# Expert weights in six chunks of up to 512 columns in place of eleven of 256

## The chip, the core and the metric

The kernel runs on one core of a Trainium2 chip. The metric is the device time of the whole program in microseconds, as the median of several executions. The core has five engines that run their own instruction streams and wait for each other by semaphores: TensorE (PE; its weight loads are shown as PEld), VectorE (DVE), ScalarE (ACT), GpSimd (POOL) and SyncE (SP), which here only issues DMAs. The DMAs are carried out by 16 DMA engines that all queues share.

## The reference

One layer of a hybrid encoder for two request groups (`x_prompt`, `x_sample`) of 512 tokens each with 16 meta tokens ahead, width 1024, all in float32. The part before the experts is a projection, differential attention, a bidirectional mLSTM and an output projection. The change touches only the last part, the expert-choice SwiGLU, where each of 16 experts picks 66 tokens of each group:

```python
def _expert_choice_moe(h, w_router, w_gate, w_up, w_down):
    xt = h.reshape(T, D)
    aff = jax.nn.softmax((xt @ w_router).astype(jnp.float32), axis=-1)
    gate, idx = lax.top_k(aff.T, cap)                      # cap = 66
    def expert(args):
        ids, wg, wu, wd = args                             # wg, wu: 1024 x 2816, wd: 2816 x 1024
        xg = xt[ids]
        return (jax.nn.silu(xg @ wg) * (xg @ wu)) @ wd
    ye = lax.map(expert, (idx, w_gate, w_up, w_down))      # 16 experts
    ye = ye * gate[..., None].astype(ye.dtype)
    return jnp.zeros((T, D), h.dtype).at[idx.reshape(-1)].add(ye.reshape(-1, D))
```

An expert has 34.6 MB of weights (three matrices of 1024 x 2816 floats), and all 16 have 554 MB, which pass through the on-chip memory once.

## The kernel before

The kernel has five stages, each a block of one stream per engine; the end of a block is a barrier at which all engines wait for the last one. Stage 4 (`project_out`) makes the output projection, the second norm and the router's affinities. Stage 5 (`experts`) first ranks the affinities (nine rounds of `max`, `match_replace` and `max_index` on VectorE), then fetches the rows of expert 0 by an indirect DMA from GpSimd (`fetch`, L1668), and then runs the experts. Expert 0 and expert 15 are written out; experts 1 to 14 are a loop on each engine (`per_expert`), so that every engine branches back 13 times.

An expert is worked through in 22 steps `m`, one for each 128 columns of w_gate and w_up. The matrices are float32, split into a high part (`whi`, ScalarE, L1785) and a rest in bf16 (`wlo`, VectorE, L1845). The split of step m+2 runs beside step m (`ahead`). In step m TensorE does `up` (16 matmuls with `whi`, L1719, and 16 with `wlo`, L1723), then `down` of step m-1 (8 matmuls with `wd`, which the trace counts as 16 records, L1735). Steps 2 to 5 also transpose the outputs of the expert before (L1747), steps 10 to 12 the rows of the expert to come (L1708). At the end of an expert there are two `down` one after the other.

The weights come by DMAs that SyncE issues in a fixed order. A group is 256 columns of w_gate and of w_up (two DMAs of 1 MB, L1289, tiles `wgu`, three slots of 16 KB a partition; a row in memory is 256 floats, 1 KB) and 256 rows of w_down (one DMA of 1 MB, L1292, tiles `wd`, four slots of 8 KB a partition; rows of 4 KB). There are eleven groups an expert. SyncE waits before each load until the slot's last user is done: `lo_ready` for `wgu`, `d_done` for `wd`.

At the end of stage 4, behind the stores of the last rows (L1360, L1366), SyncE issues `wd` of group 0, `wgu` and `wd` of group 1, `wgu` and `wd` of group 2 (L1292, L1289; `wgu` of group 0 was loaded early in the stage), and only then reaches the barrier (L1348). Group 3 and what follows are issued in stage 5, and `wgu` of group 3 waits for `wlo` of step 1.

Of the kernel before, what the change touches and what calls it, by code (L numbers as in the profile page):

```python
# [2 lines left out]

# [39 lines left out]
G = 2  # L43
T = N_META + SEQ
TZ = N_META + G * SEQ
D = 1024
KD = D // P
# [11 lines left out]
CAP = 2 * T // N_EXP  # L59
FF = 2816  # L60
# [38 lines left out]
A_S = A_W + 2 * KD * 512 * 4  # L99
A_Q = A_S + 23744  # L100
# [4 lines left out]
A_END = A_QK + 2 * HEADS * G * T * 4  # L105
NW = 6
A_WO = A_Q + 2 * KD * 256 * 4
A_MOE = A_HT


class Map:
# [3 lines left out]
        self.nc, self.base, self.at, self.end = nc, base, at, end  # L115

    def __call__(self, name, shape, dt=F32):
        n = 4
        for s in shape[1:]:
            n *= s  # L120
        assert self.at + n <= self.end, (name, self.at + n, self.end)
        t = self.nc.alloc_sbuf_tensor_at(name, shape, dt, offset=self.base + self.at)
        self.at += (n + 31) // 32 * 32
        return t
# [1136 lines left out]


NGU, ND = 3, 4


def weight_groups(nc, e):

    ring = Map(nc, e["base"], A_Q, A_END)  # L1270
    gu = [ring(f"wgu{i}", [P, 2, KD, 256]) for i in range(NGU)]
    down = [ring(f"wd{i}", [P, 2, D]) for i in range(ND)]
    whi = [ring(f"whi{i}", [P, 2, KD, P], F32R) for i in range(2)]
    return gu, down, whi


def gu_slot(j):

    return j % NGU


def load_group(eng, e, rings, loaded, expert, j, part):


    gu, down = rings[0][gu_slot(j)], rings[1][j % ND]
    if "gu" in part:
        for i, w in enumerate((e["w_gate"], e["w_up"])):
            src = w[0, bass.ds(expert, 1), :, 256 * j:256 * (j + 1)].rearrange("o (k p) f -> (o p) k f", p=P)
            eng.dma_start(gu[:, i], src).then_inc(loaded[gu_slot(j)], 16)  # L1289
    if "d" in part:  # L1290
        src = e["w_down"][0, bass.ds(expert, 1), 256 * j:256 * (j + 1), :].rearrange("o (c p) d -> (o p) c d", p=P)
        eng.dma_start(down[:], src).then_inc(loaded[NGU + j % ND], 16)  # L1292


def project_out(nc, e):

    ident, eps, mixT, mix_lo, late = (e[k] for k in "ident eps mixT mix_lo late".split())
    banks, base, sem, rings, loaded = e["banks"], e["base"], e["sem"], e["rings"], e["loaded"]
    AFF = e["AFF"]
    tiles = Map(nc, base, A_W, A_S)  # L1300
# [5 lines left out]
    xnT = [late(f"xnT{i}", [P, KD, P]) for i in range(2)]  # L1306
    wo, wo_lo, wo_loaded = (e[k] for k in "wo wo_lo wo_loaded".split())
    parts = Map(nc, base, A_WO, A_QK)
    wo_hi = parts("wo_hi", [P, KD, D], F32R)
    mix_hi = parts("mix_hi", [P, KD, G * T], F32R)  # L1310
    wr = parts("wr", [P, KD, N_EXP])
    logits = [parts(f"logits{i}", [N_EXP, P]) for i in range(2)]
    sx = parts("sx", [P, 2, 2])
    ex = parts("ex", [P, 2, 2, N_EXP])
    mx = parts("mx", [P, 2, 2, 4])

    chunks = [(None, 0)] + [(g, c) for g in range(G) for c in range(1, NC5)]
    rows = [2 * N_META] + [P] * (NZ - 1)
# [25 lines left out]
    def loads(i):  # L1344

        return 16 * (i // 2 + 1 + (1 if i % 2 == 0 else 0))

    with nc.Block() as block:  # L1348

        @block.sync  # L1350
        def _(sp):
            for i in range(2):
                for r, src in x_rows(i):
                    sp.dma_start(x[i][r, :], src).then_inc(x_loaded[i], 16)
            sp.dma_start(wr[:], e["w_router"].rearrange("o (k p) n -> (o p) k n", p=P)).then_inc(wr_loaded, 16)
            load_group(sp, e, rings, loaded, 0, 0, "gu")
            for i in range(NZ):
                sp.wait_ge(x2_ready, i + 1)
                for r, d in dram_rows(i):
                    sp.dma_start(e["out"][d, :], x2[i % 2][r, :]).then_inc(x2_stored[i % 2], 16)  # L1360
                if i + 2 < NZ:
                    for r, src in x_rows(i + 2):
                        sp.dma_start(x[i % 2][r, :], src).then_inc(x_loaded[i % 2], 16)
                sp.wait_ge(xn_ready, i + 1)
                for r, d in dram_rows(i):
                    sp.dma_start(e["xn_rows"][d, :], xn[i % 2][r, :]).then_inc(xn_stored[i % 2], 16)  # L1366

            for j in range(3):
                load_group(sp, e, rings, loaded, 0, j, "d" if j == 0 else "gu d")
            for i in range(2):  # L1370
                last = NZ - 1 - (NZ - 1 - i) % 2
                sp.wait_ge(x2_stored[i], loads(last))
                sp.wait_ge(xn_stored[i], loads(last))
# [179 lines left out]
def experts(nc, e):  # L1553
# [8 lines left out]
    ident = e["ident"]  # L1562
    AFF, rings, loaded, out, xn_rows = (e[k] for k in "AFF rings loaded out xn_rows".split())
    banks, base, sem = e["banks"], e["base"], e["sem"]
    wgu, wdown, whi = rings
    tiles = Map(nc, base, A_MOE, A_S)
    C2 = G * CAP
    RANKS = (CAP + 7) // 8 * 8
    JG = FF // 256
    M = FF // P  # L1570
    PER_BANK = 3
    wlo = [tiles(f"wlo{i}", [P, 2, KD, P], BF16) for i in range(2)]
    xg = tiles("xg", [CAP, G, D])
    xT = tiles("xT", [P, KD, C2])
    xx = tiles("xx", [P, KD, 2 * C2], F32R)
    xb = tiles("xb", [P, KD, C2], BF16)
    low = [tiles(f"low{i}", [P, 2, C2]) for i in range(2)]
    gu = [tiles(f"gu{i}", [P, 2, C2]) for i in range(2)]
# [17 lines left out]
    hi_ready, lo_ready, gu_done, low_ready, sum_ready, sil_ready, hid_ready, d_done = (  # L1596
        sem(s) for s in "hi_ready lo_ready gu_done low_ready sum_ready sil_ready hid_ready d_done".split())
# [5 lines left out]
    OUT_STEPS = {2: 0, 3: 1, 4: 2, 5: 3}  # L1603
    ROW_STEPS = {10: range(0, 3), 11: range(3, 6), 12: range(6, 8)}
    TURN = 7
    EARLY = JG % NGU

    def y_tile(k):

        at = (k % PER_BANK) * C2  # L1610
        return banks(4 + k // PER_BANK)[:, at:at + C2]

    def last_user(slots, ex, j):

        if j >= slots:
            return JG * ex + j - slots
        if isinstance(ex, int) and ex == 0:
            return None
        return JG * (ex - 1) + max(i for i in range(JG) if i % slots == j)

    def uses(slots, ex, j):

        return len(range(j % slots, JG, slots)) * ex + j // slots + 1

    def per_expert(eng, body):

        body(0, True, False)
        with eng.Fori(1, N_EXP - 1) as ex:
            body(ex, False, False)
        body(N_EXP - 1, False, True)  # L1630
# [7 lines left out]
    with nc.Block() as block:  # L1638

        @block.sync  # L1640
        def _(sp):
            def load_gu(ex, j):
                before = last_user(NGU, ex, j)
                sp.wait_ge(lo_ready, 2 * before + 2)
                load_group(sp, e, rings, loaded, ex, j, "gu")

            def body(ex, first, last):
                for j in range(3 if first else 0, JG):  # L1650
                    if j != EARLY:
                        load_gu(ex, j)
                    before = last_user(ND, ex, j)
                    if before is not None:
                        sp.wait_ge(d_done, 2 * before + 2)
                    load_group(sp, e, rings, loaded, ex, j, "d")
                    if j == JG - 1 and not last:
                        load_gu(ex + 1, EARLY)

            per_expert(sp, body)  # L1660
            sp.wait_ge(added, 32 * N_EXP)

# [26 lines left out]
        def _(pe):  # L1689
            for c in range(NC5):  # L1690
                at = PT + CCOL[c]
# [35 lines left out]
            def down(ex, m):  # L1727

                j, c = divmod(m, 2)
                if c == 0:  # L1730
                    pe.wait_ge(loaded[NGU + j % ND], 16 * uses(ND, ex, j))
# [44 lines left out]
        def _(act):  # L1776
            act.preload_act_table_set("silu_and_others")

            def split_high(ex, m):
                j, c = divmod(m, 2)  # L1780
                if c == 0:
                    act.wait_ge(loaded[gu_slot(j)], 32 * uses(NGU, ex, j))
                if not (isinstance(ex, int) and ex == 0 and m < 2):
                    act.wait_ge(gu_done, M * ex + m - 1)
                nc.scalar.activation(whi[m % 2][:], wgu[gu_slot(j)][:, :, :, c * P:(c + 1) * P], ACT.Copy).then_inc(hi_ready, 1)  # L1785

            def split_rows(ex, first):

# [49 lines left out]
        def _(dve):  # L1838
            step = chained(dve, e["dve_step"])

            def split_low(ex, m):

                j, c = divmod(m, 2)
                dve.wait_ge(hi_ready, M * ex + m + 1)
                nc.vector.tensor_tensor(wlo[m % 2][:], wgu[gu_slot(j)][:, :, :, c * P:(c + 1) * P], whi[m % 2][:].bitcast(F32),  # L1845
                                        ALU.subtract).then_inc(lo_ready, 1)

            dve.wait_ge(aT_done, 1)
# [2 lines left out]
            for r in range(RANKS // 8):  # L1851
                a, b, at = work[r % 2], work[(r + 1) % 2], slice(8 * r, 8 * r + 8)
# [94 lines left out]
```

## Time and profile before

| | |
|---|---|
| median of 3 runs | 2787.26 us (2785.95 to 2791.68) |
| profiled execution, first to last instruction (its span, the one time shown of it) | 2782.5 us |
| stage 5 begins, after the barrier | 899.8 us |
| first `up` of expert 0 | 943.46 us |
| an expert of the loop, first `up` to first `up` | 113.2 to 115.6 us |
| TensorE busy | 92% of the span |
| DMA engines in the experts, share busy | 0.9 and more in most slices |
| mean granted TensorE clock | 0.951 |

Times are microseconds from the first instruction. In a timeline a row is: start, how long, engine, line, operation, what is written from what, shapes, how many, and in brackets the idle time of the engine just before with what ended it. `SPq` is a DMA being issued by SyncE: its duration is that of the issue, not of the transfer, and "to landing" is from the start of the issue until the data are there. In the views of stretches PEclk is the granted TensorE clock (1.00 is full), then the DMA share and GB/s.

### The profile page before, as it was taken

How to read it: one execution, taken by the hardware profiler on the slowest of the kernel's cores; microseconds unless marked ns; L12 is line 12 of the kernel's file. 1: busy time of each engine (PE TensorE's matmuls, PEld its weight loads, DVE VectorE, ACT ScalarE, POOL GpSimd, SP SyncE). 2: the span in 40 equal slices, each digit the busy share in tenths (PEclk: the TensorE clock that was granted, in tenths of full speed). 3: DMA queues.
4: the chain of work that ended last, by engine and by line, in shares of the span. 5: the costliest groups of instructions: out<-in, count | busy, mean ns of one | idle time of the engine just before them, and what ended most of it. 6: DMA issues, size and time to landing. Idle time of an engine off the chain costs nothing.

```text
span 2782.5 us, 52629 instructions
## 1 busy us (share of the span) xinstructions
PE 2568.6 (92%) x21830; PEld 2363.0 (85%) x21830; DVE 1533.8 (55%) x2167; ACT 1275.9 (46%) x1979; POOL 296.5 (11%) x174
## 2 busy tenths in 40 slices
PE   7999978989797499999999999999999999999997
PEld 5777867857576499999999999999999999999997
DVE  4610138848833566565655656556565565565663
ACT  6311225744422245555545555454545455455453
POOL 3221111111220101011010110101101011010100
PEclk9999987978899699999999999999999999999998
DMA  3122110020234499998999989999899999998994
GB/s 114 50 77 74 60 33 1 1 62 1 99 113 167 149 317 331 308 330 289 332 298 310 333 285 335 295 305 330 289 337 299 304 319 300 339 302 298 323 338 130
DMA packets 447726, 624.39 MB, mean 224 GB/s; under 512 B 15669, under 2 KB 380309, under 8 KB 447509
## 3 DMA queue, kind: packets, MB, share of 16 engines
q1 hardware_dynamic: 439844, 602.79, 64.7%
q0 software_dynamic: 7664, 18.25, 3.2%
q8 instruction: 191, 3.13, 0.5%
q14 instruction: 27, 0.21, 0.0%
HBM read 597.23 MB, written 23.69 MB: 223 GB/s over the span
## 4 chain that ended last, share of the span: by engine, by line
PE 48%; issue 5%; DVE 5%; DMA 5%; ACT 3%; POOL 0%; SPq 0%; POOLq 0%; ACTq 0%; DVEq 0%
PE ps L1719 20%; PE ps L1735 16%; PE ps L1723 10%; DVE wlo L1845 4%; DMA wgu<-in_w_up 4%; ACT whi L1785 2%; PE ps L1747 1%; PE ps L1708 1%; ACT xx L1792 1%; ACT xb L1793 1%; ACT sil L1821 0%; DMA xg<-xn_rows,take 0%; DMA out_rows<-yr,give 0%; ACT low L1810 0%; DVE vals L1853 0%
## 5 line engine op out<-in xcount | busy, mean ns | idle before, releaser
L1719 PE MATMUL ps<-xx,whi 128*128 128x264 f32 x5632 | 793.0, 295 | 67.4 <-issue 62.6
L1845 DVE TENSOR_TENSOR wlo<-wgu,whi 128x2048 bf16<-128x2048 f32 x352 | 804.4, 2285 | 22.7 <-ACT whi L1785 22.7
L1719 PEld LDWEIGHTS ps<-xx,whi 128*128 128x128 f32 x5632 | 727.5, 194 | 73.4 <-issue 65.3
L1735 PE MATMUL ps<-hid,wd 128*128 128x132 f32 x5632 | 708.0, 279 | 0.3
L1785 ACT ACTIVATE whi<-wgu 128x2048 fp32r<-128x2048 f32 x352 | 669.8, 1903 | 4.1 <-DMA wgu<-in_w_up 4.1
L1735 PEld LDWEIGHTS ps<-hid,wd 128*128 128x128 f32 x5632 | 660.2, 190 | 2.3 <-DVE hid L1895 0.8
L1810 ACT ACTIVATE low<-ps 128x264 f32<-128x264 f32 x352 | 137.5, 391 | 876.9 <-PE ps L1723 876.9
L1723 PE MATMUL ps<-xb,wlo 128*128 128x132 bf16 x5632 | 397.9, 223 | 0.0
L1895 DVE TENSOR_TENSOR hid<-sil,gu 128x132 f32<-128x132 f32 x352 | 104.5, 297 | 519.0 <-ACT sil L1821 513.0
L1723 PEld LDWEIGHTS ps<-xb,wlo 128*128 128x128 bf16 x5632 | 335.1, 98 | 17.2
L1893 DVE TENSOR_TENSOR gu<-ps,low 128x264 f32<-128x264 f32 x352 | 152.1, 432 | 198.0 <-ACT low L1810 197.9
L1677 POOL DMA_INDIRECT out_rows<-yr,give x32 | 71.1, 2223 | 1688.5 <-ACT yr L1801 1683.6
L444 PE MATMUL ps<-w_hi,h_hi 128*128 128x512 f32 (+1 forms) x360 | 144.6, 402 | 4.3 <-POOL w_lo L314 4.3
L444 PE MATMUL ps<-w_lo,h_hi 128*128 128x512 f32 (+1 forms) x360 | 141.8, 394 | 0.0
L444 PE MATMUL ps<-w_hi,h_lo 128*128 128x512 f32 (+1 forms) x360 | 141.8, 394 | 0.0
L1821 ACT ACTIVATE sil<-gu 128x132 f32<-128x132 f32 x336 | 102.2, 304 | 4.8 <-DVE gu L1893 4.8
L444 PEld LDWEIGHTS ps<-w_hi,h_hi 128*128 128x128 f32 (+1 forms) x360 | 64.1, 178 | 25.3 <-POOL w_lo L314 8.3
L837 ACT ACTIVATE prob<-ps,nmax 128x528 f32<-128x528 f32 (+1 forms) x80 | 55.2, 693 | 61.5 <-DVE nmax L934 61.4
L314 POOL TENSOR_TENSOR w_lo<-w,w_hi 128x1024 fp32r<-128x1024 f32 x24 | 57.9, 2424 | 218.3 <-ACT w_hi L522 218.2
L444 PEld LDWEIGHTS ps<-w_hi,h_lo 128*128 128x128 f32 (+1 forms) x360 | 64.1, 178 | 20.1 <-issue 0.6
L1070 PEld LDWEIGHTS ps<-MV,pw 128*128 128x128 f32 (+3 forms) x480 | 59.8, 182 | 24.0 <-issue 18.1
L444 PEld LDWEIGHTS ps<-w_lo,h_hi 128*128 128x128 f32 (+1 forms) x360 | 64.2, 178 | 17.0 <-issue 0.3
(222 smaller groups left out, 2346.5 us busy)
## 6 DMA issues: line engine op xcount, KB each, us to landing
wgu<-in_w_gate SPq DMA_DIRECT2D x176, 1024.0 KB, 6.9
wgu<-in_w_up SPq DMA_DIRECT2D x176, 1024.0 KB, 9.5
wd<-in_w_down SPq DMA_DIRECT2D x176, 1024.0 KB, 10.9
w<-in_w_in SPq DMA_DIRECT2D x28, 512.0 KB, 4.9
zv_rows<-qn SPq DMA_DIRECT2D x24, 256.0 KB, 2.0
wo<-in_w_out SPq DMA_DIRECT2D x8, 512.0 KB, 7.7
out_rows<-x SPq DMA_DIRECT2D x8, 512.0 KB, 2.9
xn_rows<-xn SPq DMA_DIRECT2D x8, 512.0 KB, 2.6
```

Source lines behind the costliest of these rows:

```text
L444: mm = pe.matmul(banks(4 + i % 3, ZROWS[c])[:, 0:512], h, w, start=(k == 0 and i3 == 0), stop=(k == KD - 1 and i3 == 2))
L1070: mm = pe.matmul(banks(SUMS[n % 2], R)[:, d * (HD + 1):(d + 1) * (HD + 1)], pw[u % 2][d][0:CROWS[s], s, t:t + R], MV[0:CROWS[s], zc(g, s), ...
L1677: nc.gpsimd.indirect_dma_start(out, bass.IndirectOffsetOnAxis(ap=give[:, g, :], axis=0), yr[:, g, :], None, compute_op=ALU.add).then_inc(a ...
L1719: pe.matmul(banks(b + i)[:, 0:2 * C2], whi[m % 2][:, i, k], xx[:, k], start=(k == 0), stop=False, skip_group_check=True)
L1723: mm = pe.matmul(banks(b + i)[:, 0:C2], wlo[m % 2][:, i, k], xb[:, k], start=False, stop=(k == KD - 1), skip_group_check=True)
L1735: mm = pe.matmul(y_tile(k), wdown[j % ND][:, c, k * P:(k + 1) * P], hid[m % 2][:], start=(m == 0 and k % PER_BANK == 0), stop=(m == M - 1) ...
L1785: nc.scalar.activation(whi[m % 2][:], wgu[gu_slot(j)][:, :, :, c * P:(c + 1) * P], ACT.Copy).then_inc(hi_ready, 1)
L1810: nc.scalar.activation(low[m % 2][:], src[:, :, C2:2 * C2], ACT.Copy).then_inc(low_ready, 1)
L1821: nc.scalar.activation(sil[m % 2][:], gu[m % 2][:, 0], ACT.Silu).then_inc(sil_ready, 1)
L1845: nc.vector.tensor_tensor(wlo[m % 2][:], wgu[gu_slot(j)][:, :, :, c * P:(c + 1) * P], whi[m % 2][:].bitcast(F32), ALU.subtract).then_inc(l ...
L1893: nc.vector.tensor_tensor(gu[m % 2][:], src[:, :, 0:C2], low[m % 2][:], ALU.add).then_inc(sum_ready, 1)
L1895: nc.vector.tensor_tensor(hid[m % 2][:], sil[m % 2][:], gu[m % 2][:, 1], ALU.mult).then_inc(hid_ready, 1)
```

## The change

Per expert, w_gate and w_up come in six chunks, the first of 256 columns and five of 512. A chunk of 512 columns is two DMAs of 2 MB, whose rows in memory are 2 KB. The chunks use three slots of 32 KB a partition; the first chunk has a tile of its own (`wgu_narrow`), which lies over the first slot. `w_down` still comes in eleven loads of 1 MB; one of its four slots (`wd3`) and `whi` move to where stage 4 still has other data, and `xg`, `xx`, `wo_hi` and the router's small tiles move too. `wd` of group 3 is issued first thing in stage 5.

```diff
+CHUNKS = ((0, 2), (2, 4), (6, 4), (10, 4), (14, 4), (18, 4))
...
+    narrow = Map(nc, e["base"], A_GU, A_END)("wgu_narrow", [P, 2, KD, 256])
+    wide = [ring(f"wgu{i}", [P, 2, KD, 512]) for i in range(NGU)]
+    down = [ring(f"wd{i}", [P, 2, D]) for i in range(ND - 1)]
...
+def load_chunk(eng, e, rings, loaded, expert, c):
+    first, n = CHUNKS[c]
+    dst = chunk_tile(rings, c)
+    for i, w in enumerate((e["w_gate"], e["w_up"])):
+        src = w[0, bass.ds(expert, 1), :, P * first:P * (first + n)].rearrange("o (k p) f -> (o p) k f", p=P)
+        eng.dma_start(dst[:, i], src).then_inc(loaded[gu_slot(c)], 16)
...
 project_out, SyncE:
-            for j in range(3):
-                load_group(sp, e, rings, loaded, 0, j, "d" if j == 0 else "gu d")
+            load_down(sp, e, rings, loaded, 0, 0)
+            for j in (1, 2):
+                load_chunk(sp, e, rings, loaded, 0, j)
+                load_down(sp, e, rings, loaded, 0, j)
...
 experts, SyncE:
+            def chunk(ex, c):
+                past, owner = (ex, c - NGU) if c >= NGU else (ex - 1, c + NGU)
+                sp.wait_ge(lo_ready, M * past + sum(CHUNKS[owner]))
+                load_chunk(sp, e, rings, loaded, ex, c)
...
             def body(ex, first, last):
-                for j in range(3 if first else 0, JG):
-                    if j != EARLY:
-                        load_gu(ex, j)
...
+                chunk(ex, 3)
+                down(ex, 4)
+                chunk(ex, 4)
+                down(ex, 5)
+                down(ex, 6)
+                chunk(ex, 5)
+                down(ex, 7)
+                down(ex, 8)
+                if not last:
+                    chunk(ex + 1, 0)
+                down(ex, 9)
+                down(ex, 10)
+                if not last:
+                    chunk(ex + 1, 1)
+                    down(ex + 1, 3)
+                    down(ex + 1, 0)
+                    chunk(ex + 1, 2)
+                    down(ex + 1, 1)
+                    down(ex + 1, 2)
```

The streams of the other engines keep their instructions and their order; ScalarE waits for a load six times an expert in place of eleven.

What SyncE issues at the end of stage 4 and the start of stage 5, before the change (the second unconditional branch is the first row of stage 5):

```order
L1292 DMA wd_7509<-in_w_down 128x2x1024
L1289 DMA wgu_7507<-in_w_gate 128x8x256
L1289 DMA wgu_7507<-in_w_up 128x8x256
L1292 DMA wd_7510<-in_w_down 128x2x1024
L1289 DMA wgu_7508<-in_w_gate 128x8x256
L1289 DMA wgu_7508<-in_w_up 128x8x256
L1292 DMA wd_7511<-in_w_down 128x2x1024
L1348 UNCONDITIONAL_BRANCH
L1640 UNCONDITIONAL_BRANCH
L1289 DMA wgu_7506<-in_w_gate 128x8x256
```

and after it:

```order
L1279 DMA wd_7510<-in_w_down 128x2x1024
L1273 DMA wgu_7508<-in_w_gate 128x8x512
L1273 DMA wgu_7508<-in_w_up 128x8x512
L1279 DMA wd_7511<-in_w_down 128x2x1024
L1273 DMA wgu_7509<-in_w_gate 128x8x512
L1273 DMA wgu_7509<-in_w_up 128x8x512
L1279 DMA wd_7512<-in_w_down 128x2x1024
L1335 UNCONDITIONAL_BRANCH
L1629 UNCONDITIONAL_BRANCH
L1279 DMA wd_7513<-in_w_down 128x2x1024
L1273 DMA wgu_7507<-in_w_gate 128x8x512
```

The same seven DMAs stand ahead of the barrier, but four of them carry 2 MB in place of 1 MB, so 11 MB in place of 7 MB; the load of `wd` of group 3 moved ahead of the next `wgu`.

## Rows read from the trace of the kernel before

**Rows 1.** The page: busy by engine; costliest groups (busy, mean ns | idle, releaser).
```profile
PE 2568.6 (92%) x21830; PEld 2363.0 (85%) x21830; DVE 1533.8 (55%) x2167; ACT 1275.9 (46%) x1979; POOL 296.5 (11%) x174
...
L1719 PE MATMUL ps<-xx,whi 128*128 128x264 f32 x5632 | 793.0, 295 | 67.4 <-issue 62.6
L1845 DVE TENSOR_TENSOR wlo<-wgu,whi 128x2048 bf16<-128x2048 f32 x352 | 804.4, 2285 | 22.7 <-ACT whi L1785 22.7
...
L1785 ACT ACTIVATE whi<-wgu 128x2048 fp32r<-128x2048 f32 x352 | 669.8, 1903 | 4.1 <-DMA wgu<-in_w_up 4.1
```
**Rows 2.** Who TensorE waited for in 950 to 2740 us: total, times, longest.
```profile
PE ps L1719 <- issue: 62.6, 13, 4.9
PE ps L1719 <- DVE wlo L1845: 1.1, 2, 0.7
```
**Rows 3.** Timeline of TensorE at the ends of experts 0, 1 and 2.
```profile
1051.38 2.22 PE L1719 MATMUL ps<-xx,whi 128*128 128x264 f32 x16
...
1164.58 3.88 PE L1719 MATMUL ps<-xx,whi 128*128 128x264 f32 x16 [4.91 <-issue]
...
1262.95 2.19 PE L1719 MATMUL ps<-xx,whi 128*128 128x264 f32 x16
...
1267.70 2.18 PE L1719 MATMUL ps<-xx,whi 128*128 128x264 f32 x16
...
1279.37 3.88 PE L1719 MATMUL ps<-xx,whi 128*128 128x264 f32 x16 [4.83 <-issue]
```
**Rows 4.** Timeline of ScalarE, its longest wait for a load.
```profile
1612.35 1.91 ACT L1785 ACTIVATE whi<-wgu 128x2048 fp32r<-128x2048 f32 x1 [0.58 <-DMA wgu<-in_w_up]
```
**Rows 5.** Timeline of SyncE's issues ahead of the barrier, then first rows behind it.
```profile
884.61 0.44 SPq L1292 DMA_DIRECT2D wd<-in_w_down  x1
...
886.96 3.79 SPq L1292 DMA_DIRECT2D wd<-in_w_down  x1
890.79 0.67 SPq L1289 DMA_DIRECT2D wgu<-in_w_gate  x1
891.50 3.99 SPq L1289 DMA_DIRECT2D wgu<-in_w_up  x1
895.53 3.63 SPq L1292 DMA_DIRECT2D wd<-in_w_down  x1
899.76 1.28 ACT L1777 ACT_TABLE_LOAD   x1 [6.93 <-PEq L1348]
...
899.80 1.15 PE L1692 MATMUL ps<-ident,AFF 16*32 16x16 f32 x5 [7.58 <-PEq L1348]
```
**Rows 6.** DMA issues within 884 to 896 us: count, size, us to landing.
```profile
wd<-in_w_down SPq DMA_DIRECT2D x1, 1024.0 KB, 6.0
...
wd<-in_w_down SPq DMA_DIRECT2D x1, 1024.0 KB, 12.2
wgu<-in_w_gate SPq DMA_DIRECT2D x1, 1024.0 KB, 11.4
```
**Rows 7.** Stretches: busy by engine, then PEclk, DMA share, GB/s.
```profile
893.00:895.00 2.00, 0.00 (x0) 0.00 (x0) 0.26 (x2) 0.00 (x0) 0.00 (x0) 1.00 1.10 348
904.50:906.50 2.00, 0.00 (x0) 0.00 (x0) 1.93 (x6) 0.27 (x1) 0.00 (x0) 0.50 1.01 402
907.00:926.00 19.00, 0.31 (x2) 0.18 (x2) 18.11 (x38) 0.00 (x0) 3.58 (x1) 0.50 0.00 1
931.00:936.00 5.00, 0.00 (x0) 0.00 (x0) 0.00 (x0) 0.00 (x0) 0.00 (x0) 0.50 1.09 254
1160.00:1162.00 2.00, 0.00 (x0) 0.00 (x0) 1.00 (x1) 1.96 (x3) 0.00 (x0) 1.00 1.02 397
```
**Rows 8.** The loads of `w_out` (L1027), eight of 512 KB, in stage 3.
```profile
L1027 SPq DMA_DIRECT2D wo<-in_w_out x8: 362/442/905, 727.8 to 731.3; - x8
...
DMA to landing us min/median/max: 3.4/7.7/10.2
```
**Rows 9.** The chain of waits, 880 to 960 us, around the fetch of rows.
```profile
921.93 0.18 DVE take L1868
...
927.69 8.92 DMA xg<-xn_rows,take
...
943.46 3.78 PE ps L1719 x16
```
**Rows 10.** Timeline: SyncE beside that fetch.
```profile
926.52 0.37 SPq L1289 DMA_DIRECT2D wgu<-in_w_gate  x1
926.94 0.58 SPq L1289 DMA_DIRECT2D wgu<-in_w_up  x1
```
**Rows 11.** Timeline and line view: the fetch of rows for expert 3.
```profile
1204.67 0.96 POOL L1668 DMA_INDIRECT xg<-xn_rows,take  x1 [0.31 <-issue]
...
DMA to landing us min/median/max: 10.1/10.7/11.3
...
L1708 PE MATMUL ps<-ident,xg x16: 222/225/228, 1219.2 to 1229.7; 66*128 66x66 f32 x16
```

More of the change, by code:

```diff
@@ L117, in __call__ @@
     def __call__(self, name, shape, dt=F32):
-        n = 4
+        n = 2 if dt == BF16 else 4
         for s in shape[1:]:
@@ L1263, with gu_slot, chunk_tile, load_down @@
 NGU, ND = 3, 4
+A_GU = A_Q - 4096
+CHUNKS = ((0, 2), (2, 4), (6, 4), (10, 4), (14, 4), (18, 4))
 def weight_groups(nc, e):
[L1270 to L1292, printed above, removed]
+    ring = Map(nc, e["base"], A_GU, A_END)
+    narrow = Map(nc, e["base"], A_GU, A_END)("wgu_narrow", [P, 2, KD, 256])
+    wide = [ring(f"wgu{i}", [P, 2, KD, 512]) for i in range(NGU)]
+    down = [ring(f"wd{i}", [P, 2, D]) for i in range(ND - 1)]
+    low_part = Map(nc, e["base"], A_MOE, A_S)
+    down.append(low_part(f"wd{ND - 1}", [P, 2, D]))
+    return narrow, wide, down, low_part
+def gu_slot(c):
+    return c % NGU
+def chunk_tile(rings, c):
+    return rings[0] if c == 0 else rings[1][gu_slot(c)]
+def load_chunk(eng, e, rings, loaded, expert, c):
[4 more added lines that the diff above has]
+        eng.dma_start(dst[:, i], src).then_inc(loaded[gu_slot(c)], 16)
+def load_down(eng, e, rings, loaded, expert, j):
+    src = e["w_down"][0, bass.ds(expert, 1), 256 * j:256 * (j + 1), :].rearrange("o (c p) d -> (o p) c d", p=P)
+    eng.dma_start(rings[2][j % ND][:], src).then_inc(loaded[NGU + j % ND], 16)
 def project_out(nc, e):
@@ L1308, in project_out @@
     parts = Map(nc, base, A_WO, A_QK)
-    wo_hi = parts("wo_hi", [P, KD, D], F32R)
-    mix_hi = parts("mix_hi", [P, KD, G * T], F32R)
     wr = parts("wr", [P, KD, N_EXP])
@@ L1315, in project_out @@
     mx = parts("mx", [P, 2, 2, 4])
+    wo_hi = parts("wo_hi", [P, KD, D], F32R)
+    mix_hi = parts("mix_hi", [P, KD, G * T], F32R)
     chunks = [(None, 0)] + [(g, c) for g in range(G) for c in range(1, NC5)]
@@ L1355, in _ @@
             sp.dma_start(wr[:], e["w_router"].rearrange("o (k p) n -> (o p) k n", p=P)).then_inc(wr_loaded, 16)
-            load_group(sp, e, rings, loaded, 0, 0, "gu")
+            load_chunk(sp, e, rings, loaded, 0, 0)
             for i in range(NZ):
@@ L1564, in experts @@
     banks, base, sem = e["banks"], e["base"], e["sem"]
-    wgu, wdown, whi = rings
-    tiles = Map(nc, base, A_MOE, A_S)
+    wdown, tiles = rings[2:]
     C2 = G * CAP
     RANKS = (CAP + 7) // 8 * 8
-    JG = FF // 256
     M = FF // P
     PER_BANK = 3
+    whi = [tiles(f"whi{i}", [P, 2, KD, P], F32R) for i in range(2)]
     wlo = [tiles(f"wlo{i}", [P, 2, KD, P], BF16) for i in range(2)]
-    xg = tiles("xg", [CAP, G, D])
+    xg = Map(nc, base, e["rows_at"] + 640, A_GU)("xg", [CAP, G, D])
     xT = tiles("xT", [P, KD, C2])
-    xx = tiles("xx", [P, KD, 2 * C2], F32R)
+    xx = Map(nc, base, A_S + 512, e["rows_at"])("xx", [P, KD, 2 * C2], F32R)
     xb = tiles("xb", [P, KD, C2], BF16)
@@ L1605, in experts @@
     TURN = 7
-    EARLY = JG % NGU
     def y_tile(k):
@@ L1611, in y_tile, with chunk_of, raw_tile, down_loads @@
         return banks(4 + k // PER_BANK)[:, at:at + C2]
[L1613 to L1623, printed above, removed]
+    def chunk_of(m):
+        c = max(i for i, (first, _) in enumerate(CHUNKS) if first <= m)
+        return c, m - CHUNKS[c][0]
+    def raw_tile(m):
+        c, at = chunk_of(m)
+        return chunk_tile(rings, c)[:, :, :, at * P:(at + 1) * P]
+    def down_loads(ex, j):
+        return len(range(j % ND, M // 2, ND)) * ex + j // ND + 1
     def per_expert(eng, body):
@@ L1641, in _, with down @@
         def _(sp):
[L1642 to L1645, printed above, removed]
-            def body(ex, first, last):
-                for j in range(3 if first else 0, JG):
-                    if j != EARLY:
-                        load_gu(ex, j)
[L1653 to L1658, printed above, removed]
+            def chunk(ex, c):
+                past, owner = (ex, c - NGU) if c >= NGU else (ex - 1, c + NGU)
+                sp.wait_ge(lo_ready, M * past + sum(CHUNKS[owner]))
+                load_chunk(sp, e, rings, loaded, ex, c)
+            def down(ex, j):
+                past, owner = (ex, j - ND) if j >= ND else (ex - 1, max(i for i in range(M // 2) if i % ND == j))
+                sp.wait_ge(d_done, M * past + 2 * owner + 2)
+                load_down(sp, e, rings, loaded, ex, j)
+            def body(ex, first, last):
+                chunk(ex, 3)
[17 more added lines that the diff above has]
+                    down(ex + 1, 2)
+            load_down(sp, e, rings, loaded, 0, 3)
             per_expert(sp, body)
@@ L1730, in down @@
                 if c == 0:
-                    pe.wait_ge(loaded[NGU + j % ND], 16 * uses(ND, ex, j))
+                    pe.wait_ge(loaded[NGU + j % ND], 16 * down_loads(ex, j))
                 pe.wait_ge(hid_ready, M * ex + m + 1)
@@ L1779, in split_high @@
             def split_high(ex, m):
-                j, c = divmod(m, 2)
-                if c == 0:
-                    act.wait_ge(loaded[gu_slot(j)], 32 * uses(NGU, ex, j))
+                c, at = chunk_of(m)
+                if at == 0:
+                    act.wait_ge(loaded[gu_slot(c)], 32 * (2 * ex + c // NGU + 1))
                 if not (isinstance(ex, int) and ex == 0 and m < 2):
                     act.wait_ge(gu_done, M * ex + m - 1)
-                nc.scalar.activation(whi[m % 2][:], wgu[gu_slot(j)][:, :, :, c * P:(c + 1) * P], ACT.Copy).then_inc(hi_ready, 1)
+                nc.scalar.activation(whi[m % 2][:], raw_tile(m), ACT.Copy).then_inc(hi_ready, 1)
             def split_rows(ex, first):
@@ L1841, in split_low @@
             def split_low(ex, m):
-                j, c = divmod(m, 2)
                 dve.wait_ge(hi_ready, M * ex + m + 1)
-                nc.vector.tensor_tensor(wlo[m % 2][:], wgu[gu_slot(j)][:, :, :, c * P:(c + 1) * P], whi[m % 2][:].bitcast(F32),
+                nc.vector.tensor_tensor(wlo[m % 2][:], raw_tile(m), whi[m % 2][:].bitcast(F32),
                                         ALU.subtract).then_inc(lo_ready, 1)
```

## The prediction

> **What bounds the kernel now.** I read the costliest groups first. The change is made in how weights arrive, so the question is who waits for them. ScalarE is the only reader of `wgu` that waits for its DMA, and over 352 steps it lost 4.1 us to that [rows 1]; the longest of these 12 waits is 0.58 us [rows 4]. It stands in the last but one step of an expert, ahead of the split for the next expert, which TensorE needs only after two more steps. So I counted it as nothing on the path.
>
> Then I asked TensorE's waits over the whole stretch of the experts: 62.6 us in 13 waits on "issue", 1.1 us on VectorE, and none on a DMA [rows 2]. A plain step is 4.75 us from `up` to `up` (1262.95 to 1267.70) and TensorE is busy all through it. The 13 waits are the 13 branches back of the loop: where expert 0 runs on into expert 1 there is none (the row at 1051.38 has no bracket), where expert 1 goes to expert 2 TensorE idles 4.91 us, then 4.83, and the first `up` behind it takes 3.88 us in place of 2.18 at a lower granted clock [rows 3]. In short: the experts are bound by TensorE and by its branch, not by the loads, although the DMA engines are nearly always busy. A DMA engine that is busy is not one that is late.
>
> The one place where SyncE's loads are on the path is the barrier between stages 4 and 5. TensorE stood idle 7.58 us there and ScalarE 6.93 us, until SyncE had issued its last load: that issue ran from 895.53 to 899.16, and 0.6 us later the others go on [rows 5]. Everything behind it (the ranking on VectorE, the fetch of rows, the first `up` at 943.46) is one chain [rows 9].
>
> **What the change does at that barrier.** SyncE still issues seven loads ahead of it, but 11 MB in place of 7 MB. Issuing is not free: it holds SyncE when too much is queued. The second `wd` took 3.79 us and returned at 890.75, and the first `wd` had landed at 884.61 + 6.0 = 890.6. The third took 3.63 us and returned at 899.16, and the second had landed at 886.96 + 12.2 = 899.2 (the third too reads 12.2) [rows 5, 6]. So a `wd` returns when the `wd` before it has landed. Between these landings lie 8.6 us for the 3 MB of gate, up and `wd` (366 GB/s). After the change 5 MB lie between them.
>
> How long do 4 MB with rows of 2 KB take? Rows of 1 KB ran at 348 GB/s (893 to 895), rows of 4 KB at 402 (904.5 to 906.5) [rows 7]. The cost of a row is a part by its bytes and a fixed part; by these two rates a MB takes 3.01 us with 1 KB rows, 2.61 us with 4 KB rows, and so about 2.74 us with 2 KB rows. Four MB are 11.0 us, where two MB took 6.0 us: the second `wd` lands 5.0 us later. If 2 KB rows are no faster than 1 KB rows it is 6.0 us, if as fast as 4 KB rows 4.4 us.
>
> What exactly is full, descriptors or bytes, the trace decides only in part. By descriptors (one per row) the same count stands in the queue as before, but each of `wgu` takes longer; that adds to the 5.0 us at most the time of a few rows, 0.8 us if a third of the next gate load has to be gone. By bytes, when SyncE returned at 899.16 the last three loads were still queued, 3 MB; after the change the last 3 MB are `wd` and `up`, so it would have to wait for gate of chunk 2 as well, 5.5 us more, together 10.5 us. Against bytes stands the load of `w_out`: eight loads of 512 KB were issued by 731.3 + 0.4, none taking over 0.905 us, and the last landed at 731.3 + 10.2 [rows 8]; at about 0.4 MB a us that is some 3.7 MB queued without a stall, with 4 KB rows, few descriptors. I take descriptors and **+5.2 us**.
>
> The Trainium skill (DMA: Bandwidth & Descriptors, "Where 436 GB/s comes from") says that for transfers from HBM a core is held to about 358 GB/s. By that rule 2 KB rows would gain little over 1 KB, and the four MB would take 11.7 us, a delay of 5.7 us in place of 5.0. The trace speaks against the rule as a ceiling: 402 GB/s with 4 KB rows, in a stretch of 2 us [rows 7].
>
> Is the delay hidden anywhere? Between 907 and 926 us the DMA engines are idle (0.00) and the ranking alone runs [rows 7]. It starts after the barrier, uses nothing that is loaded, and so simply moves. The loads that end later (by about 10 us) and `wd` of group 3, now first in stage 5, still end before the ranking does.
>
> **The fetch of rows for expert 0.** It is on the chain: 8.92 us from the second issue until `xg` is there [rows 9], while the next gate and up loads, issued at 926.5 and 926.94, are in flight [rows 10]. The two share the engines: 254 GB/s at a share of 1.09 between 931 and 936 [rows 7]. After the change what it shares with has rows of 2 KB (twice the bytes a row). If the engines take turns by rows, the fetch is slower. At the 5 us in which both flow, the `wgu` rows (254 GB/s times 5 us less the fetched 0.54 MB is 0.73 MB) cost about 2.2 us of the 5, and rows of 2 KB cost 1.8 times one of 1 KB: 1.8 us more. At the least it is nothing (turns by bytes, or the fetch waits for its own descriptors), at the most the 8.92 us stretch by 1.8, 7 us. I take **+1.5 us**.
>
> **The loop.** The same bytes, fewer and larger loads: 12 gate and up DMAs an expert in place of 22. Each chunk is waited for earlier than before in steps: chunk 5 (steps 18 to 21) may go once the split of step 9 is done and is needed when step 16 runs, some 7 steps or 33 us, and takes 11 us plus two `wd` ahead of it at 2.6 us. The tightest is chunk 2 of the next expert: issued when step 21 is split, needed by the split for step 6, 5 steps and the branch later, 30 us for 11 us. `wd` of group 1 stands behind it in the queue and is needed in step 3: 4.7 us of the last step, the branch with its 7 us, and three steps of 5, 27 us, for 11.0 + 2.6. So nothing becomes late; the 4.1 us of ScalarE vanish and give nothing. Splits on ScalarE (1.90 us) and VectorE read the same number of elements with a wider stride; I cost that at nothing, since ScalarE and VectorE are busy 46% and 55% of the span [rows 1], and a step would have to grow by over 1 us on either before TensorE noticed. The fetch of rows in the loop has a margin: the second issue at 1204.67 and 10.1 us to landing is 1214.8, wanted at 1219.2 [rows 11]; 1.8 us more fits in 4.4 us. **0 us.**
>
> **Sum.** 5.2 + 1.5 = 6.7 us on the profiled execution, whose span is 2782.5 us, so 2789.2; the median of the runs is 4.8 us above that span, launch and end, which do not change. Forecast 2787.3 + 6.7 = **2794.0 us**. Its own range is +3 to +10 (delay 4.4 to 6.8, fetch 0 to +3): 2790 to 2797.
>
> **Rivals.**
>
> *A. The barrier is held by bytes* (slower still). The delay is 10.5 us in place of 5.2, sum 12: 2799. Chance 0.10; for it, that 3 MB were queued at 899.16; against it, the `w_out` loads.
>
> *B. The delay does not come* (no change). The larger loads have no more descriptors than the smaller, and if SyncE is held by how many DMAs are queued and not by landings, it returns sooner. Then 0 to +2: 2788. Against it: twice a return fell within 0.2 us of a landing [rows 5, 6]. Chance 0.13.
>
> *C. The branch gets cheaper* (faster). After a branch back TensorE needs its instructions, which come through the same DMA engines. In the kernel before, `wd` rows of 4 KB are what flows at that moment (397 GB/s between 1160 and 1162 [rows 7]); after it, the 2 KB rows of chunk 2. If the instruction transfer queues behind several rows in each engine, shorter rows give back 0.3 to 0.6 us of the 4.8, 4 to 8 us over 13 branches; and if the idle gets short enough that the clock stays, each `up` at 3.88 goes to 2.18 and more, up to 26 us in all. It decides once a branch gains more than (6.7 + 5.6)/13 = 0.95 us; with the clock kept once, that is easy, without it not. Price: -4 - 26 + 6.7, down to about 2764; without the clock about 2789. Against it: the 13 idles differ by little (two of them 4.91 and 4.83 [rows 3]). The Trainium skill (Runtime: NRT & Kernel Launch, "Instruction fetch mechanics") says that a taken branch outside a window of two pages forces a DMA fetch of the target page before execution goes on; by that rule the 13 waits stay as they are in number, and the trace agrees, 13 waits for 13 branches back [rows 2]. Chance that it wins by over 5.6 us: 0.12.
>
> *D. The branch gets dearer,* by the same mechanism with a fuller queue: +0.3 us times 13, together +10.6, 2798. Chance 0.07.
>
> **How the numbers follow.** The main case has 0.58. About 0.2% of this kernel, 5.6 us, is what can be told from no change, so slower begins at 2792.8, which cuts the main case: 0.38 of it lies above, 0.20 below. Slower: 0.38 + 0.10 + 0.07 = 0.55. Same: 0.20 + 0.13 = 0.33. Faster: 0.12. The range holds the main case, A, B and D and the weak half of C: 2784 to 2801.
>
> **What would show it.** Right: the third `wd` ahead of the barrier is issued until about 904.4 and ScalarE's table load behind it starts at about 905; the ranking is 21 us as before; from the second fetch issue to `xg` 9 to 12 us; TensorE waits 13 times, 4.7 to 5.1 us each, and for no DMA; a plain step is 4.74 to 4.75 us; ScalarE's wait for `wgu` is near 0. Wrong: a start of stage 5 at 899.8 (B) or 910 (A), branch idles off 4.8 by over 0.5 us (C, D), a wait of TensorE or ScalarE on a load in the loop, or splits longer than their 1.90 and 2.29 us [rows 1].

## The result and the profile after

| | before | after |
|---|---|---|
| median of 14 runs each | 2787.94 us | 2794.48 us |
| ratio after/before | | 1.0025, 95% interval 1.0017 to 1.0033 |
| profiled execution's own time | not shown | 2796.07 us |
| its span | 2782.5 us | 2794.3 us |

The change costs 6.5 us, with an interval of some 4.7 to 9.2 us. In the two profiled executions the difference is larger, 11.8 us. Of that, 4.05 us arise before SyncE issues the first `wd` (884.61 against 888.66), in stages whose instructions are the same in both. The profiles of the later experiments put that same issue anywhere between 885.3 and 891.4 us, both of these with the small groups, so this part is scatter between executions. I compare from that issue on. Around the span lie 2796.07 - 2794.3 = 1.8 us; the 4.8 us that I had put around the span of the kernel before was 3 us of scatter besides.

The costliest groups of the page after, as in [rows 1]:

```profile
L1724 PE MATMUL ps<-xx,whi 128*128 128x264 f32 x5632 | 794.7, 295 | 68.1 <-issue 63.1
...
L1790 ACT ACTIVATE whi<-wgu 128x2048 fp32r<-128x2048 f32 x320 | 609.3, 1904 | 0.0
```

and TensorE's longest waits from 950 to 2760 us (total, times, longest), which answer to [rows 2]:

```profile
PE ps L1724 <- issue: 63.1, 13, 5.1
PE ps L1724 <- DVE xx L1889: 2.9, 1, 2.9
PE ps L1724 <- DVE wlo L1849: 1.1, 2, 0.6
```

The 4.1 us of ScalarE on its loads are gone, and TensorE's waits are what they were: 13 branches, 63.1 us against 62.6. (The 2.9 us belong to the first `up`, which the wider stretch takes in.)

The barrier, which answers to [rows 5]; SyncE's issues and then ScalarE's and TensorE's first rows behind it:

```profile
888.66 0.44 SPq L1279 DMA_DIRECT2D wd<-in_w_down  x1
889.14 0.83 SPq L1273 DMA_DIRECT2D wgu<-in_w_gate  x1
890.02 0.94 SPq L1273 DMA_DIRECT2D wgu<-in_w_up  x1
891.00 5.47 SPq L1279 DMA_DIRECT2D wd<-in_w_down  x1
896.52 1.21 SPq L1273 DMA_DIRECT2D wgu<-in_w_gate  x1
897.77 6.61 SPq L1273 DMA_DIRECT2D wgu<-in_w_up  x1
904.42 6.42 SPq L1279 DMA_DIRECT2D wd<-in_w_down  x2
...
910.20 1.28 ACT L1782 ACT_TABLE_LOAD   x1 [14.81 <-PEq L1335]
...
910.24 1.15 PE L1697 MATMUL ps<-ident,AFF 16*32 16x16 f32 x5 [15.46 <-PEq L1335]
```

(The last issue row merges the third `wd` with that of group 3 behind the barrier.) TensorE's wait went from 7.58 to 15.46 us. From the first `wd` issue to ScalarE's table load it is 21.54 us, before 899.76 - 884.61 = 15.15: **+6.4 us**. The landings, issue times 891 and 904.4 (us to landing, last column), as in [rows 6]:

```profile
wd<-in_w_down SPq DMA_DIRECT2D x1, 1024.0 KB, 17.1
...
wd<-in_w_down SPq DMA_DIRECT2D x1, 1024.0 KB, 17.4
```

and the rates with rows of 2 KB in flight, as in [rows 7] (PEclk, DMA share and GB/s at the end):

```profile
895.00:901.00 6.00, 0.00 (x0) 0.00 (x0) 0.40 (x2) 0.37 (x2) 0.00 (x0) 0.65 1.05 393
901.00:905.00 4.00, 0.00 (x0) 0.00 (x0) 0.00 (x0) 0.00 (x0) 0.00 (x0) 0.50 1.05 391
```

The second `wd` landed at 891.00 + 17.1 = 908.1, 19.4 us behind the first issue; before, 899.2 - 884.61 = 14.6. So the landing is 4.8 us later, and 1.5 of the 6.4 us (with rounding) lie behind it: SyncE returned from its third `wd` later behind that landing than before.

The chain behind the barrier, as in [rows 9]:

```profile
932.36 0.17 DVE take L1872
...
938.13 9.31 DMA xg<-xn_rows,take
...
954.29 3.89 PE ps L1724 x16
```

Barrier to list is 22.2 us as before (22.2), the fetch 9.31 against 8.92. From the first `up` to the end it is 2794.3 - 954.29 = 1840.0 us, before 2782.5 - 943.46 = 1839.0: +1.0 us. That is no more than the scatter of this stretch: over all profiles with the loop it is 1838.7 to 1840.9 us with the chunks and 1838.4 to 1839.1 with the small groups in the places of before; only the part that experiment 9 looks at repeats. Sum from the first `wd` issue: 6.4 + 0.4 + 1.0 = 7.8 us, within the interval of the runs.

### The profile page after: what moved, and what is told of

Read it like the earlier page. It is cut to its first block, busy times and chain, and to the rows that moved or that the text cites. A ratio compares the mean times of both kernels' runs of the same rounds, so it can differ in the third digit from the quotient of the medians.

```text
span 2794.3 us, 52081 instructions
## 1 busy us (share of the span) xinstructions
PE 2573.9 (92%) x21830; PEld 2365.6 (85%) x21830; DVE 1534.5 (55%) x2167; ACT 1275.0 (46%) x1979; POOL 296.6 (11%) x174
## 4 chain that ended last, share of the span: by engine, by line
PE 56%; issue 4%; DVE 3%; ACT 3%; DMA 1%; POOL 0%; POOLq 0%; DVEq 0%; ACTq 0%
PE ps L1724 24%; PE ps L1740 19%; PE ps L1728 11%; DVE wlo L1849 2%; ACT whi L1790 1%; PE ps L1752 1%; PE ps L1713 1%; ACT xx L1797 1%; ACT xb L1798 1%; DMA xg<-xn_rows,take 0%; DMA out_rows<-yr,give 0%; ACT low L1815 0%; DVE gu L1897 0%; DVE vals L1857 0%; DVE index L1860 0%
## 5 line engine op out<-in xcount | busy, mean ns | idle before, releaser
L1724 PE MATMUL ps<-xx,whi 128*128 128x264 f32 x5632 | 794.7, 295 | 68.1 <-issue 63.1
L1849 DVE TENSOR_TENSOR wlo<-wgu,whi 128x2048 bf16<-128x2048 f32 x320 | 731.2, 2285 | 0.0
L1790 ACT ACTIVATE whi<-wgu 128x2048 fp32r<-128x2048 f32 x320 | 609.3, 1904 | 0.0
L1849 DVE TENSOR_TENSOR wlo<-wgu_narrow,whi 128x2048 bf16<-128x2048 f32 x32 | 73.1, 2288 | 22.7 <-ACT whi L1790 22.7
```

The lines of the kernel that those rows point to most:

```text
L1724: pe.matmul(banks(b + i)[:, 0:2 * C2], whi[m % 2][:, i, k], xx[:, k], start=(k == 0), stop=False, skip_group_check=True)
L1790: nc.scalar.activation(whi[m % 2][:], raw_tile(m), ACT.Copy).then_inc(hi_ready, 1)
L1849: nc.vector.tensor_tensor(wlo[m % 2][:], raw_tile(m), whi[m % 2][:].bitcast(F32), ALU.subtract).then_inc(lo_ready, 1)
```

## Experiments

The measured times of one group of runs share runs of the kernel before; ratios are to those.

**1. Only what is needed ahead of the barrier.** The changed kernel, with four loads moved into stage 5.

```diff
 project_out, SyncE
             load_down(sp, e, rings, loaded, 0, 0)
-            for j in (1, 2):
-                load_chunk(sp, e, rings, loaded, 0, j)
-                load_down(sp, e, rings, loaded, 0, j)
+            load_chunk(sp, e, rings, loaded, 0, 1)
 experts, SyncE
+            load_down(sp, e, rings, loaded, 0, 1)
+            load_chunk(sp, e, rings, loaded, 0, 2)
+            load_down(sp, e, rings, loaded, 0, 2)
             load_down(sp, e, rings, loaded, 0, 3)
```

> The changed kernel, with only wd of group 0 and chunk 1 issued ahead of the barrier; wd 1, chunk 2, wd 2 and wd 3 are the first issues of stage 5. Theory (SyncE's issuing ahead of the barrier is the loss): SyncE returns from the up DMA of chunk 1 within 3 us, so ScalarE and TensorE leave the barrier about 0.6 us after VectorE's last work of stage 4, a wait of some 1 us in place of 15 us; the loads (12 MB, 31 us from 889) still end when the ranking does, and nothing in the loop waits for them. Time: about 13.5 us under the changed kernel, 7 us under the kernel before (ratio 0.9975). Rival (the loss is that more bytes have to arrive before expert 0): the time stays at that of the changed kernel, ratio 1.0025, with the wait now on a load in expert 0.

Measured: 2781.46 us, ratio 0.9982 (0.9973 to 0.9991), against 1.0025 of the changed kernel some 12 us less, where I had expected 13.5. The table load behind the barrier:

```profile
897.18 1.28 ACT L1783 ACT_TABLE_LOAD   x1 [0.75 <-PEq L1335]
```

The wait is 0.75 us in place of 14.81, and no engine waits for a load in the loop. The theory holds: it was SyncE's issuing, not the arrival of bytes. The same bytes arrive, and expert 0 starts earlier.

**2. The same move with the small groups.** As 1, on the kernel before: `wd` of group 1 and all of group 2 are issued first in stage 5.

> The kernel before (groups of 256 columns), with wd 1, group 2's gate, up and wd issued first in stage 5 in place of ahead of the barrier. Theory: the 5.9 us between VectorE's last work of stage 4 and the barrier's end go, 2782 us, ratio 0.998. Against the run with the large chunks and the same move this one shows what the large chunks do in the loop: by the theory nothing, both within 2 us of each other; by the rival that large chunks speed the experts up, the one with large chunks is faster by more than 2 us, by the rival that they slow the fetch of rows and the loop, slower by more than 2 us.

Measured: 2778.88 us, ratio 0.9977 (0.9966 to 0.9988), ScalarE's wait again 0.75 us. The two intervals overlap; by medians the small groups are 2.6 us ahead, which these runs alone don't settle.

**3. What holds SyncE: number of DMAs.** The changed kernel, its two chunks ahead of the barrier as twice as many DMAs of half the size, rows still of 2 KB.

```diff
+            for a in (0, KD // 2):
+                eng.dma_start(dst[:, i, a:a + KD // 2], src[:, a:a + KD // 2]).then_inc(to, 16)
```

> The changed kernel, with the two chunks ahead of the barrier issued as DMAs of 1 MB (four of the eight blocks of 128 rows each, still 2 KB rows): the same bytes and the same number of descriptors, 11 DMAs in place of 7. If SyncE is held by descriptors in the queue (about 114 for each DMA engine left when it returns), the barrier ends as late as in the changed kernel, within 1 us, ratio 1.0025. If it is held by a number of DMAs in flight (some 2.5), it ends about 4 us later, ratio 1.004. If by the landing of the wd before, also as in the changed kernel; that rule is told from descriptors by the changed kernel itself, where the return came 1.5 us behind the landing.

Measured: 2796.99 us, ratio 1.0042 (1.0027 to 1.0058).

```profile
888.95 0.43 SPq L1285 DMA_DIRECT2D wd<-in_w_down  x1
...
911.35 1.28 ACT L1788 ACT_TABLE_LOAD   x1 [15.67 <-PEq L1341]
```

From the first `wd` issue to the table load 22.4 us, in the changed kernel 21.54: +0.9 us, where a limit on the number of DMAs would have given 4 by my estimate. The number of DMAs is not what is full.

**4. What holds SyncE: descriptors or bytes.** The same two chunks as halves of 256 columns: the same bytes, rows of 1 KB, twice the descriptors.

```diff
+            for a in (0, 256):
+                eng.dma_start(dst[:, i, :, a:a + 256], src[:, :, a:a + 256]).then_inc(to, 16)
```

> The changed kernel, with the two chunks ahead of the barrier loaded as halves of 256 columns: the same bytes, twice the rows (1 KB each) and so twice the descriptors. Descriptors (some 114 for each DMA engine still queued when SyncE returns): 4 MB at 1 KB rows take 12.0 in place of 10.8 us, twice, and the return comes when wd, the last half and part of the half before it are left, so that all of gate of chunk 2 and half of its up have landed by then; the barrier ends 5 to 9 us later than in the changed kernel (ScalarE waits 20 to 24 us), ratio 1.005. Rival, SyncE held until the wd before has landed: 1.2 us later. Rival, held by bytes (4.3 MB left): 2 us later.

Measured: 2800.91 us, ratio 1.0061 (1.0045 to 1.0076).

```profile
886.24 0.43 SPq L1285 DMA_DIRECT2D wd<-in_w_down  x1
...
913.28 1.28 ACT L1788 ACT_TABLE_LOAD   x1 [18.69 <-PEq L1341]
```

27.04 us from the first `wd` issue, 5.5 us more than the changed kernel: inside what descriptors give (5 to 9), outside 1.2 (landings) and 2 (bytes). The halves are also twice as many DMAs; against experiment 3, which has as many, it is 4.6 us more for the rows alone. ScalarE's wait of 18.69 us is below the 20 to 24 that I had written, since ScalarE ended its last work of stage 4 later, 8.4 us behind that issue in place of 6.7.

The traces list every packet of the DMA engines, so what was still queued when a `wd` issue returned can be counted: what SyncE had issued, less the packets that had ended, as a mean of the 16 engines. The two numbers of a cell are the second and the third `wd`.

| | descriptors an engine | MB in all | behind the landing of the `wd` before |
|---|---|---|---|
| kernel before | 121, 123 | 2.8, 2.8 | 0.1, 0.0 us |
| changed kernel | 111, 114 | 4.2, 4.3 | 1.8, 1.5 us |
| experiment 3 | 108, 106 | 4.1, 4.0 | 1.8, 1.9 us |
| this experiment | 121, 126 | 2.8, 2.9 | 6.2, 6.0 us |

The bytes differ by half and the distance from the landing by 6 us, the descriptors by a fifth at most. So neither bytes nor the landing of the `wd` before holds SyncE. It is the descriptors queued, though not one fixed count of them: held issues of `wgu` of 64 rows an engine returned with 145 to 173 queued. The descriptors that stood ahead of the one being issued were 77 to 110 at every return after a hold in the four kernels. Why it is a band and not one number stays open.

**5. The fetch of rows alone.** As 1, and chunk 3 of expert 0 waits until the rows are there.

```diff
             def body(ex, first, last):
+                if first:
+                    sp.wait_ge(xg_loaded, 32)
                 chunk(ex, 3)
```

> As the changed kernel with the late loads, and chunk 3 of expert 0 waits until the rows of expert 0 are fetched, so that the fetch has the DMA engines to itself. Theory of the prediction (the fetch and the weights' rows take turns in the DMA engines): from the second fetch issue to the rows' landing 5 to 7 us in place of 9.3, some 3 us under the run with the late loads, ratio 0.9965. Rival (the fetch waits for its own descriptors): 9 us as before and no gain. Chunk 3 is not needed until step 8, so nothing else should wait.

Measured: 2776.55 us, ratio 0.9968 (0.9956 to 0.9980), 4.9 us under experiment 1 by medians. The fetch in the chain, of experiment 1:

```profile
924.64 9.36 DMA xg<-xn_rows,take
```

of this one:

```profile
923.10 4.34 DMA xg<-xn_rows,take
```

The fetch takes 4.3 us alone and 9.4 beside the weights; 5.0 us were contention, more than the 2 to 4 that I had expected. But it is the same with rows of 1 KB: 8.92 us before, 9.40 in experiment 2, against 9.31 and 9.36 with rows of 2 KB. Each is one profile, and they differ by up to 0.5 us within one size of row. So the contention is there, and an effect of the row's size is not to be seen.

**6. Both moves with the small groups.** The wait of experiment 5 added to 2.

> The kernel before (groups of 256 columns) with both moves: late loads, and group 3 of expert 0 waits for the fetched rows. Theory: the barrier's 5.9 us and some 5 us of the fetch go, 2775 to 2777 us, ratio 0.996 to 0.997, and so the same within 2 us as the changed kernel with both moves (2776.6): the size of the chunks is worth nothing in the loop. Rival (large chunks help a little in the loop): it is over 3 us slower than that.

Measured: 2774.32 us, ratio 0.9962 (0.9948 to 0.9975), 2.2 us under experiment 5 by medians with intervals that overlap. The rival (small groups over 3 us slower) is out.

**7. The experts written out, large chunks.** Experiment 5 with

```diff
-        with eng.Fori(1, N_EXP - 1) as ex:
+        for ex in range(1, N_EXP - 1):
             body(ex, False, False)
```

> The changed kernel with both moves and with experts 1 to 14 written out in place of the loop, so that no engine branches back. Theory: TensorE's 13 waits on issue go (62.5 us), and with them the 13 first steps at the lower clock (a first step of 5.0 us in place of 3.6, 1.4 us each, 18 us): about 2776.6 - 80 = 2696 us, ratio 0.968, an expert in 108.7 us. Rival (the experts are then bound by the loads, 34.6 MB in 108.7 us being 318 GB/s): waits of ScalarE or TensorE on loads, and less than 60 us gained.

Measured: 2690.85 us, ratio 0.9665 (0.9651 to 0.9678), 86 us less than experiment 5 with its loop, where I had forecast 80. TensorE's waits from 950 to 2640 us:

```profile
PE ps L1727 <- DVE wlo L1852: 9.7, 15, 0.7
```

and its rows from expert 1 to 2, where [rows 3] had an idle of 4.91 us and an `up` of 3.88:

```profile
1147.70 3.85 PE L1743 MATMUL ps<-hid,wd 128*128 128x132 f32 x32
...
1151.42 2.21 PE L1727 MATMUL ps<-xx,whi 128*128 128x264 f32 x16
```

All 13 waits on issue are gone, and with them the slow first `up`. The branch was what bound the experts beside TensorE's own work. What it had hidden is small: TensorE now waits 15 times for VectorE's `wlo`, 9.7 us in all, where experiment 5 over the same stretch has one such wait of 0.4 us. No engine waits for a load.

**8. The experts written out, small groups.** Experiment 6 with the same edit.

> The kernel before with both moves and the experts written out. It tells whether the large chunks are worth something once the branch no longer covers late loads. Theory: rows of 1 KB need about 95 us of DMA an expert and the indirect DMAs some 5 more, which fits in 108.7 us, and ScalarE's waits for wgu grow from 0.4 to at most 2 us at each expert's end, with some 5 us of slack before TensorE feels them: within 3 us of the one with large chunks. Rival: TensorE waits at each expert's start and it is 10 to 40 us slower than that.

Measured: **2686.80 us**, ratio 0.9650 (0.9637 to 0.9663), the fastest of all, 99 us under the runs of the kernel before that were taken with it (2785.39). TensorE's waits and ScalarE's splits:

```profile
PE ps L1723 <- DVE wlo L1849: 9.9, 15, 0.7
```

```profile
L1789 ACT ACTIVATE whi<-wgu 128x2048 fp32r<-128x2048 f32 x352 | 670.2, 1904 | 0.0
```

ScalarE's waits for `wgu`, 4.1 us in the loop, are 0.0 here, where I had expected them to grow. By medians it is 4 us faster than experiment 7, outside the 3 us that I had expected at most, though the intervals overlap. Large chunks buy nothing even without the branch.

**9 and 10. The places of the tiles.** In experiments 2, 6 and 8 the small groups were each time 2 to 4 us ahead by medians, so I looked for a constant difference in the loop. From the first `up` of step 6 to that of step 21 an expert takes 72.3 us with groups of 256 and 72.35 with chunks of 512. Two kernels with small groups and with `xx` at its place in the changed kernel: in 10 by that one line, in 9 with `xg` at its new place too and `whi` moved.

```diff
-    xx = tiles("xx", [P, KD, 2 * C2], F32R)
+    xx = Map(nc, base, A_S + 512, e["rows_at"])("xx", [P, KD, 2 * C2], F32R)
```

Neither edit moves only what its name says. Tiles are laid out one behind the other, so with `xx` gone from its row every tile behind it (`xb`, `hid` and others, which TensorE reads too) lies at least 8448 bytes lower in each partition, in 9 as in 10. And in 9 `whi` starts 8 KB below its place in the changed kernel, where `wd3` lies ahead of it, and so do all tiles laid out behind it.

> The kernel before with both moves (256 columns), and with whi, xg and xx in the places that the changed kernel gives them. It asks where a small loss of the large chunks in the loop comes from: from the first up of step 6 to that of step 21, an expert of the loop takes 72.29 us with groups of 256 columns and 72.35 us with chunks of 512, alike in all their profiles (1012.1 against 1012.9 us over 14 experts). If it is the tiles' places, this kernel shows 1012.9; if it is the size of the loads, 1012.1.

> As the one before, with xx alone moved. If whi or xg, not xx, makes the difference, it shows 1012.1 where the other shows 1012.9; if it is the size of the loads, both show 1012.1.

Measured: 2777.55 and 2773.97 us, one run each, too few for a time to count. The first `up` of steps 6 and 21 of expert 2, in experiment 6, in the changed kernel, in 9, and in 10:

```profile
1184.58 2.18 PE L1723 MATMUL ps<-xx,whi 128*128 128x264 f32 x16
...
1256.88 2.18 PE L1723 MATMUL ps<-xx,whi 128*128 128x264 f32 x16
```

```profile
1206.65 2.18 PE L1724 MATMUL ps<-xx,whi 128*128 128x264 f32 x16
...
1279.00 2.20 PE L1724 MATMUL ps<-xx,whi 128*128 128x264 f32 x16
```

```profile
1187.93 2.20 PE L1723 MATMUL ps<-xx,whi 128*128 128x264 f32 x16
...
1260.29 2.20 PE L1723 MATMUL ps<-xx,whi 128*128 128x264 f32 x16
```

```profile
1183.37 2.20 PE L1723 MATMUL ps<-xx,whi 128*128 128x264 f32 x16
...
1255.80 2.19 PE L1723 MATMUL ps<-xx,whi 128*128 128x264 f32 x16
```

That is 72.30, 72.35, 72.36 and 72.43 us. Over the 14 experts of the loop it sums to 1012.1, 1012.9, 1012.9 and 1014.1 us, and the other profiles agree: 1012.1 in all with the small groups in the places of before, 1012.9 or 1013.0 in all with the chunks. With small loads and most of the changed kernel's places the loop runs at the changed kernel's pace to the hundredth, so the places alone make a difference of this size, and the size of the loads need not enter; the exact places of the changed kernel with small loads were not run. Experiment 10 is slower still, which neither of my two expectations for it had (1012.1 in both cases). Which tile it is, and why TensorE is 4 to 9 ns a step slower by where it lies, is open. It is worth 1 to 2 us in all, and the part of the 2 to 4 us beyond that is not explained by anything I can tell from scatter.

## Why the prediction was right

The time (2794.0 forecast, 2794.48 measured) and the sign came from the right step, SyncE's return at the barrier. That it fits to half a microsecond is luck: one term came out 1.2 us larger, one 1.1 us smaller, a third of some 1 us was missed, and the scatter of a single profile is several microseconds.

- *The bound.* TensorE and its branch, not the loads: right. ScalarE's 4.1 us vanished and gave nothing; the 13 waits stayed (63.1 us), and experiment 7 took away the 13 waits and 86 us.
- *The barrier, +5.2 us: measured +6.4.* The first part, how much later the second `wd` lands, was forecast 5.0 and came as 4.8; the rate of 2 KB rows, put between those of 1 and 4 KB at some 383 GB/s, was 391 to 393. The second part was too small. The step "a `wd` returns when the `wd` before it has landed" held in the kernel before within 0.2 us; after, the second `wd` returned at 896.47, 1.8 us behind the landing at 894.66, and the third at about 909.6, 1.5 us behind the one at 908.1. I had bounded that at 0.8 us and taken 0.2. So what failed in this term is the step to "a `wd` returns when the `wd` before it has landed": that was a coincidence of the kernel before, and in experiment 4 a `wd` returned 6 us behind such a landing. Rows of twice the size leave the queue at half the pace, so some such lag follows from descriptors, but its exact size I can't derive. Descriptors, not bytes: right by experiments 3 and 4. Rival A is out, since the barrier's end would have been 4 us later still, and so is B. The sign that I had named for A, a start of stage 5 at 910, did come by the letter (910.20); but 4.05 us of it had arisen before the first `wd` was issued, and without them it is 906.1, between my 905 and A's 910.
- *The fetch, +1.5 us: measured +0.4,* and by experiments 1 and 2 (9.36 and 9.40 us) nothing of it need be due to the chunks. The step that failed is "if the engines take turns by rows, rows of 2 KB cost more". The fetch does share the engines, at 5 us, but no more with long rows.
- *The loop, 0 us: measured about +1,* of which +0.8 us over steps 6 to 21 repeats in every profile. The missing term is, by experiment 9, most likely the tiles' places. I had costed only ScalarE's and VectorE's accesses at nothing and had not asked for TensorE's reads at a new place.
- *The ceiling of 358 GB/s* that the Trainium skill states (DMA: Bandwidth & Descriptors, "Where 436 GB/s comes from"), by which the delay would have been 0.7 us larger: the 393 and 391 GB/s over 10 us speak against it again.
- *Rivals C and D.* The 13 idles are 4.76 to 5.15 us against 4.74 to 4.91, with 2 KB rows at that moment in place of 4 KB ones. In both kernels the trace has one packet of 16 KB on an instruction queue in each of the 13 idles, begun 1.7 to 2.2 us into it and taking 1.0 to 1.1 us. So the fetch behind a branch is there as C and D had it, but the rows in flight change it by nothing to be seen (63.1 against 62.6 us in all).
- The chance of slower was 0.55, and the ratio's interval, 1.0017 to 1.0033, straddles 1.002: it was close, as said.

## What to carry to other kernels

A load ahead of a barrier is not free because nobody waits for its data: the engine that issues it can be held by a full queue, and the barrier then waits for the issuer. Look at the duration of the last issues and at who waits behind them, and move what isn't needed at once behind the barrier; here that turned a loss of 6.5 us into a gain of some 5, and the older, smaller loads did at least as well. Before loads are made larger, ask whether any engine waits for one: here the waits for loads were 4.1 us in all, and the idle time on "issue", once for each branch back, led to 86 us.

## What the runs showed of the hardware that I had not expected

- SyncE's issue is held by descriptors queued, not by DMAs or bytes: twice the rows and twice the DMAs for the same bytes made the barrier 5.5 us later, twice the DMAs alone 0.9 us. Where a `wd` returned, 106 to 126 descriptors an engine were queued in four kernels, in 2.8 to 4.3 MB.
- An indirect fetch of 132 rows of 4 KB took 4.3 to 4.7 us alone and 8.9 to 9.4 beside weight loads, from its second issue on, the same beside rows of 1 and of 2 KB.
- One branch back cost 6.6 us: 86 us over 13, of which 62.5 us are idle on issue. Most of the rest is slower work behind each idle: in the kernel before, from 1164.6 to 1168.5 us, the granted clock was 0.50, the lower of its two levels (1.2 GHz), and the first `up` took 3.88 us in place of 2.18.
- The same matmuls ran 4 to 9 ns a step slower with tiles that they read at other addresses, constant over all experts.
